# Gate and up units of the last 1040 tokens cut to other widths, and the orders around sample states and transposes changed

**Trace summary.** How to read it: one execution, slowest core, us unless ns; L and a number is a source line. 1 busy time by engine, 2 the same in 40 slices (tenths; PEclk the granted TensorE clock), 3 DMA queues, 4 the chain that set the end, 5 groups by cost and what they waited for, 6 DMA issues and landing times.

```text
span 925.7 us, 13219 instructions; the slowest of 8 cores (914.2 to 925.7 us)
## 1 busy us (share of the span) xinstructions
PE 801.7 (87%) x4360; PEld 377.5 (41%) x4360; DVE 517.3 (56%) x808; ACT 323.2 (35%) x557; POOL 255.8 (28%) x335
## 2 busy tenths in 40 slices
PE   0678795977689697899999889999999999999993
PEld 0334343533235243444444344444444444444441
DVE  6597779796684636495355356422222226556563
ACT  1457473633634522553542351312112111111111
POOL 4413532353121431312133211211100004343433
PEclk9999699889888898999999999999999999999997
DMA  7997532407328736733545662599964152333211
GB/s 208 183 196 146 142 137 91 112 27 158 93 74 193 152 66 135 149 95 74 122 87 120 144 136 92 172 184 182 181 99 78 24 183 100 95 105 97 89 69 46
DMA packets 50626, 111.85 MB, mean 121 GB/s; under 512 B 7472, under 2 KB 25600, under 8 KB 50048
## 3 DMA queue, kind: packets, MB, share of 16 engines
q0 software_dynamic: 11744, 40.60, 27.8%
q1 hardware_dynamic: 33488, 65.56, 22.6%
q10 hardware_dynamic: 5328, 4.85, 1.6%
HBM read 119.05 MB, written 32.61 MB: 164 GB/s over the span
## 4 chain that ended last, share of the span: by engine, by line
PE 64%; DVE 13%; issue 7%; ACT 7%; DMA 6%; SPq 1%; POOL 1%; DVEq 0%; ACTq 0%; POOLq 0%
PE ps L928 31%; PE ps L1105 17%; PE ps L794 5%; PE ps L767 4%; PE ps L762 3%; DVE s_U L1601 2%; DMA h_d<-s_Rr 1%; DVE s_X L1542 1%; PE ps L777 1%; DMA gla_s<-s_hTf 1%; DMA g_d<-s_gst 1%; DMA s_hTf<-sg 1%; DVE s_bst L1510 1%; ACT s_hTf L1317 1%; DVE s_hTf L1762 1%
## 5 line engine op out<-in xcount | busy, mean ns | idle before, releaser
L928 PE MATMUL ps<-s_hT,s_wgu 128*128 128x512 bf16 (+1 forms) x1760 | 326.4, 342 | 19.2 <-DMA s_wgu<-wgu 5.7
L928 PEld LDWEIGHTS ps<-s_hT,s_wgu 128*128 128x128 bf16 x1760 | 146.8, 98 | 190.0 <-issue 32.6
L1105 PE MATMUL ps<-s_wd,s_gT 128*128 128x512 bf16 (+1 forms) x748 | 161.8, 379 | 1.5 <-DVE s_gT L1747 1.5
L1340 ACT ACTIVATE s_stmp<-ps 128x512 f32<-128x512 f32 (+1 forms) x110 | 56.7, 516 | 182.1 <-PE ps L928 119.8
L762 PE MATMUL ps<-s_hT,s_win 128*128 128x512 bf16 (+3 forms) x488 | 105.2, 370 | 10.6 <-DVE s_hT L1523 3.5
L1747 DVE TENSOR_TENSOR s_gT<-s_stmp,ps 128x512 bf16<-128x512 f32 (+1 forms) x73 | 38.8, 532 | 132.6 <-PE ps L928 119.6
L1105 PEld LDWEIGHTS ps<-s_wd,s_gT 128*128 128x128 bf16 (+1 forms) x748 | 72.6, 97 | 90.4 <-issue 2.5
L620 POOL DMA_DIRECT2D s_wgu<-wgu x52 | 29.3, 564 | 239.2 <-PE ps L928 163.5
L1484 ACT ACTIVATE s_dres<-s_dres,s_rs 128x512 f32<-128x512 f32 (+1 forms) x34 | 25.9, 809 | 142.1 <-POOL s_rs L740 142.1
L1747 DVE TENSOR_TENSOR s_gst<-s_stmp,ps 128x512 bf16<-128x512 f32 x37 | 25.3, 685 | 89.5 <-ACT s_stmp L1340 38.5
L762 PEld LDWEIGHTS ps<-s_hT,s_win 128*128 128x128 bf16 (+1 forms) x488 | 43.1, 101 | 65.8 <-issue 26.9
(11 more groups left out here) (163 smaller groups left out, 1003.5 us busy)
## 6 DMA issues: line engine op xcount, KB each, us to landing
s_wgu<-wgu POOLq DMA_DIRECT2D x52, 512.0 KB, 7.0
h_d<-s_Rr SPq DMA_DIRECT2D x17, 512.0 KB, 5.6
s_dres<-h_d SPq DMA_DIRECT2D x16, 512.0 KB, 3.7
y_p<-s_dres SPq DMA_DIRECT2D x32, 256.0 KB, 2.2
h_d<-s_X SPq DMA_DIRECT2D x15, 512.0 KB, 6.3
s_Rr<-h_d SPq DMA_DIRECT2D x15, 512.0 KB, 5.3
s_X<-xp SPq DMA_DIRECT2D x14, 512.0 KB, 4.7
s_wd<-wd POOLq DMA_DIRECT2D x11, 512.0 KB, 14.1
```

The costliest lines, as they stand in the source:

```text
L928: m = e.matmul(ps[:, b, 0:N], lhsT=wgu[:, x, g, k, :], rhs=hT[:, k, c0:c0 + N], start=(k == 0), stop=(k == 7))
L1105: t = e.matmul(ps[0:P, b, :], lhsT=gT[:, f, c0:c0 + P], rhs=wd[:, f, 512 * half:512 * half + 512], start=(f == 0), stop=(f == NF - 1))
L1340: e.activation(out=stmp[:, 0:N], in_=ps[:, M.bank("gu", f, t, 0), 0:N], func=AF.Silu).then_inc(*up("act_done", "ev", "gu", f, t, 0))
```

**Timings so far.**

| | us |
|---|---|
| median of 3 runs | 928.83 (928.21 to 929.6) |
| the profiled execution | 927.38 |
| span of its slowest core, 7 | 925.7 |
| spans of the eight cores | 914.2 to 925.7 |
| mean granted TensorE clock of core 7 | 0.95 of 2.4 GHz |
| TensorE matmuls busy | 801.7 (87%) |
| DVE, ACT, POOL busy | 517.3, 323.2, 255.8 |

**Task.**

```python
h = layer_norm(concat(meta, x))                      # 16 meta tokens, then 2048; samples apart
p = h @ w_in                                         # x | gate | q | k | v | output gate | low-rank a
u = causal_conv(x_lru, width 4)                      # RG-LRU group, 512 channels
h_t = a_t * h_(t-1) + sqrt(1 - a_t**2) * (i_t * u_t) # a_t = exp(-8 r_t softplus(-lam)); r, i: sigmoids of block products
y_lru = h_t * gelu(g_lru)
S_t = diag(exp(log_a_t)) S_(t-1) + k_t v_t           # GLA, 4 heads of 64 x 128
o_t = q_t S_t;  y_gla = rms_norm(o_t) * silu(g_gla)
h = layer_norm(alpha*h + concat(y_lru, y_gla) @ w_out)
h = layer_norm(alpha*h + (silu(h @ wg) * (h @ wu)) @ wd)   # d_ff = 2816, 22 slices f of 128
```

**Modification.**

1. **Widths.** The last 1040 columns, 1024 tokens and the 16 samples, become one run. For f below 4 the units t = 5, 6 have 264 columns each (before: 512 and 16); for the others t = 7, 8, 9 have 348, 346 and 346 (before: 512, 512 and 16). The samples' columns are copied by ACT behind the tokens' in hT (`hTs`), after the last gelu. A unit waits for the tiles that its columns touch (`ftiles`).
2. **Copies.** All of L = 1's transposes and those of L = 0 from tile 5 on are copied by ACT (`on_act`); `aev` goes from DVE to ACT; the first copy of v of a block goes ahead of ACT's cast.
3. **Samples.** `samp_decay(n)` goes from behind the last gelu of blocks 0 and 1 to ahead of the first; `load_S` of the second half goes right behind `load_vb(1, 0)` on SP; `samp_kv(n-1, 0)` from between the convolutions to ahead of them, `samp_kv(n-1, 1)` from behind `igate` to behind `qk(n, 1)`.
4. **DVE.** `lscan(n, 2)` and `lscan(n, 3)` go from ahead of the second tile's `mask` to behind its row sums and behind the next `mix`; `fin(1, ·)` goes a tile later.
5. **POOL.** `ytk(4n)` goes ahead of `hlast`; of block 2's weight loads 7 comes with 6, and 10, 12 and 14 get places of their own: 12 behind the `rstd` of the next input, where 11 and 12 stood together ahead of it. Load 34 is issued ahead of four waits.

```diff
@@ -302,7 +302,7 @@
         return (0, 3) if UIX[t] == 0 else (1, UO[UIX[t] - 1])
 
     def on_act(L, t):
-        return (t if L == 0 else UIX[t]) % 2 == 0
+        return L == 1 or t >= 5 or t % 2 == 0
 
     def xrows(t):
         return xp[128 * (t - 1):128 * t, :]
@@ -315,13 +315,14 @@
                 (f, 1) for f in range(7, 15)]}
     INNER = FILL[2] + FILL[3]
     FEARLY = [(f, t) for t in (1, 2) for f in range(4)]
-    FLATE = [(f, t) for f in range(4) for t in (3, 4)] + [
-        (f, t) for f in range(4, NF) for t in range(5) if (f, t) not in INNER]
+
+    FLATE = [(f, t) for f in range(4) for t in (5, 6)] + [
+        (f, t) for f in range(4, NF) for t in (1, 7, 8, 9) if (f, t) not in INNER]
     FALL = INNER + FEARLY + FLATE
     FIX = {ft: i for i, ft in enumerate(FALL)}
 
     LOADS = [[(f, 0)] for f in range(15)] + [[(f, 0), (f, 1)] for f in range(15, NF)] + [[(f, 1)] for f in range(7, 15)]
-    LOADS += [[(f, t) for t in range(5) if (f, t) not in INNER] for f in range(NF)]
+    LOADS += [[ft for ft in FEARLY + FLATE if ft[0] == f] for f in range(NF)]
     LBUF = [2 + l % 2 if l < 15 else (3, 2, 0, 1)[(l - 15) % 4] for l in range(len(LOADS))]
     LOF = {ft: l for l, us in enumerate(LOADS) for ft in us}
 
@@ -330,8 +331,8 @@
 
     def llast(l):
         return max(LOADS[l], key=lambda ft: FIX[ft])
-    LOADAT = {(2, "start"): (0, 1), (2, "r0"): (2,), (2, "r1"): (3, 4, 5), (2, "x1"): (6,), (2, "hl"): (7, 8), (2, "y0"): (9, 10),
-              (2, "y1"): (11, 12), (2, "y2"): (13, 14), (2, "y3"): (15, 16),
+    LOADAT = {(2, "start"): (0, 1), (2, "r0"): (2,), (2, "r1"): (3, 4, 5), (2, "x1"): (6, 7), (2, "hl"): (8,), (2, "y0"): (9,),
+              (2, "r2"): (10,), (2, "y1"): (11,), (2, "r3"): (12,), (2, "y2"): (13,), (2, "r4"): (14,), (2, "y3"): (15, 16),
               (3, "start"): (17, 18), (3, "r0"): (19, 20), (3, "r1"): (21, 22), (3, "x1"): (23,), (3, "hl"): (24,),
               (3, "y0"): (25, 26), (3, "y1"): (27, 28), (3, "y2"): (29, 30, 31), (3, "y3"): (32, 33)}
     FILLAT = {(2, "k"): 0, (2, "w0"): 1, (2, "g2"): 1, (2, "t0"): 1, (2, "kt"): 1, (2, "w1"): 1, (2, "b0"): 1, (2, "a1"): 1, (2, "b1"): 1,
@@ -350,7 +351,13 @@
         return fill
 
     def fcols(t):
-        return (512 * t, 512, 512 * t) if t < 4 else (ME, NS, 2048)
+
+        return (512 * t, 512) if t < 4 else (1536 + 264 * (t - 5), 264) if t < 7 else ((1024, 348), (1372, 346), (1718, 346))[t - 7]
+
+    def ftiles(t):
+
+        c0, N = fcols(t)
+        return range(c0 // 128, (min(c0 + N, TX) - 1) // 128 + 1)
     DO = list(range(0, 8)) + [16] + list(range(8, 16))
 
 
@@ -469,12 +476,12 @@
         spill_h1(0)
         load_r(3)
         load_vb(1, 0)
+        load_S(1, 0)
+        load_S(1, 1)
         spill_h(11)
         load_x(13)
-        load_S(1, 0)
         spill_h1(1)
         load_r(4)
-        load_S(1, 1)
         spill_h(12)
         load_x(14)
         spill_h1(2)
@@ -691,35 +698,40 @@
                 rstd(1, p + 1)
             xmul(n, 2)
             xmul(n, 3)
+            load_at(n, "hl")
+            ytk(4 * n)
+            load_at(n, "y0")
             for c in range(4):
                 hlast(n, c)
             if n == 3:
                 M.same(("osm", "hl"), ("hl", 3, 3))
-            load_at(n, "hl")
-            ytk(4 * n)
-            load_at(n, "y0")
             if nx:
                 rstd(0, t_of(n + 1, 2))
+            load_at(n, "r2")
+            ytk(4 * n + 1)
             if n >= 1:
                 rstd(1, p + 2)
-            ytk(4 * n + 1)
             load_at(n, "y1")
             if nx:
                 rstd(0, t_of(n + 1, 3))
+            load_at(n, "r3")
             ytk(4 * n + 2)
             load_at(n, "y2")
             if n >= 1:
                 rstd(1, p + 3)
+            load_at(n, "r4")
             ytk(4 * n + 3)
             load_at(n, "y3")
         for i in range(4):
             rstd(1, 12 + i)
+        load_f(34)
         w.wait_ge(*at("mm", "wo", 15, 1))
         w.wait_ge(*at("cast", 1, 15))
         w.wait_ge(*at("sp", 1, 15))
         w.wait_ge(*at("mm", "T", 1, 15))
         for l in range(34, len(LOADS)):
-            load_f(l)
+            if l > 34:
+                load_f(l)
             k = l - 34
             if k < 11:
                 e.dma_start(out=wd[:, 2 * k:2 * k + 2, :], in_=wd_in[:, 2 * k:2 * k + 2, :]).then_inc(*land("ld_wd", "wd", k))
@@ -917,11 +929,13 @@
             M.same(("mm", "oS", hp), ("oS", hp))
 
         def fgu(f, t):
-            c0, N, o0 = fcols(t)
+            c0, N = fcols(t)
             x = LBUF[LOF[f, t]]
             w.wait_ge(*at("wgu", LOF[f, t]))
-            for i in range(4 * t, 4 * t + 4) if t < 4 else (16,):
+            for i in ftiles(t):
                 w.wait_ge(*at("ev", "T", 1, i))
+            if c0 + N > TX:
+                w.wait_ge(*at("hTs"))
             for g in range(2):
                 b = room("gu", f, t, g)
                 for k in range(8):
...
@@ -1348,6 +1374,7 @@
         for n in range(NB):
             nx = n < 3
             p = 4 * (n - 1)
+            aev(n)
             xl(n, 0)
             zexp(n, 0)
             xl(n, 1)
@@ -1366,9 +1393,9 @@
             tanh(n, 0)
             tanh(n, 1)
             fill(n, "w0")
+            vev(4 * n)
             if nx:
                 cast(0, t_of(n + 1, 0))
-            vev(4 * n)
             if n == 3:
                 cast(1, 16)
             fill(n, "g2")
@@ -1436,16 +1463,19 @@
                         evA(0, t_of(n + 1, 1))
                     if n >= 1:
                         evA(1, p)
-                        cast(1, p + 1)
+                if (i, n) in ((2, 1), (1, 2), (1, 3)):
+                    cast(1, p + 1)
+                if i == 3 and nx:
+                    cast(0, t_of(n + 1, 2))
+            if n < 2:
+                samp_decay(n)
             if n >= 1:
                 cast(1, p + 2)
+            if n >= 1:
+                evA(1, p + 1)
             gelu(n, 0)
             square(4 * n + 3)
             fill(n, "gg0")
-            if n >= 1:
-                evA(1, p + 1)
-            if nx:
-                cast(0, t_of(n + 1, 2))
             gelu(n, 1)
             fill(n, "gg1")
             if nx:
@@ -1460,8 +1490,10 @@
                 w.wait_ge(*at("mm", "ggs"))
                 e.activation(out=smg[:].rearrange("p h j -> p (h j)"), in_=ps[:, M.bank("ggs"), 0:64],
                              func=AF.Gelu_apprx_tanh).then_inc(*up("act_done", "ev", "ggs"))
-            if n < 2:
-                samp_decay(n)
+
+        w.wait_ge(*at("mm", "gg", 3, 3))
+        w.wait_ge(*at("ev", "T", 1, 16))
+        e.activation(out=hT[:, :, TX:TX + NS], in_=hT[:, :, ME:ME + NS], func=AF.Copy).then_inc(*up("act_done", "hTs"))
         evA(1, 10)
         cast(1, 11)
         if on_act(1, 11):
@@ -1766,9 +1789,10 @@
         for n in range(NB):
             nx = n < 3
             p = 4 * (n - 1)
-            aev(n)
             if n >= 2:
                 fin(1, p - 1)
+            if n in (1, 2):
+                samp_kv(n - 1, 0)
             if n == 2:
                 w.wait_ge(*at("ssq", 7))
                 e.memset(osq[:, 128:256], 1.0).then_inc(*up("dve_done", "ones"))
@@ -1780,8 +1804,6 @@
             cums(n, 0)
             conv(n, 1)
             cums(n, 1)
-            if n in (1, 2):
-                samp_kv(n - 1, 0)
             if n >= 2:
                 evV(1, p - 2)
             conv(n, 2)
@@ -1790,6 +1812,8 @@
             if n >= 2:
                 evV(1, p - 1)
             qk(n, 1)
+            if n in (1, 2):
+                samp_kv(n - 1, 1)
             if nx:
                 stats(0, t_of(n + 1, 0))
             fill(n, "k")
@@ -1801,8 +1825,6 @@
                 fin(1, 16)
             igate(n, 0)
             igate(n, 1)
-            if n in (1, 2):
-                samp_kv(n - 1, 1)
             fill(n, "w0")
             vev(4 * n + 1)
             if n >= 1:
@@ -1853,14 +1875,13 @@
                     fill(n, "a%d" % i)
                     mask(g)
                     statev(g)
-                if i == 0:
-                    lscan(n, 2)
-                    lscan(n, 3)
-                else:
+                if i >= 1:
                     osg(g - 1)
                     rsum(g - 1)
-                if i == 1 and n >= 1:
-                    fin(1, p + 1)
+                if i == 1:
+                    lscan(n, 2)
+                    if n >= 2:
+                        fin(1, p + 1)
                 fill(n, "b%d" % i)
                 if i == 1:
                     if nx:
@@ -1869,18 +1890,21 @@
                     if n >= 1:
                         evV(1, p)
                         mix(p + 2)
+                    lscan(n, 3)
                 if i == 2:
                     if nx:
                         fin(0, t_of(n + 1, 2))
                     ytev(g - 2)
-                    if n >= 1:
-                        fin(1, p + 2)
+                    if n == 1:
```

(3 more changed lines are left out.)

27 lines of the change are left out of this document (15 added, 12 removed).

**Effect.** Faster: a run takes 2.5% less time than it did.

| | us |
|---|---|
| before, median of 4 runs | 928.52 (927.4 to 929.6) |
| after, median of 4 runs | 904.39 (903.55 to 908.67) |
| ratio | 0.975 (95% interval 0.9716 to 0.9783) |
| profiled execution after, span of its slowest core, 4 | 905.15, 903.3 |
| spans of the eight cores after | 891.6 to 903.3 |

What follows compares the result with a forecast made beforehand. TensorE was taken as the bound, busy 801.7 of 925.7 us. Terms −10.8 (with block 0's −4.4), −3.9, −4.8, −3.6 and −5.5 sum to −28.6: 927.38 to 898.8, plus 1.45 for the median, 900 us; range 886 to 916.

Steps and rivals of the forecast that it cites:

- The likeliest case: Whole kernel: the summed forecast of 900 us, own range 893 to 907, chance 0.53.
- the rival that gives the widths nothing: Tail: by the Trainium skill's matmul rule the re-cut gains 0 and the time is 905; chance 1 in 25.
- signs set for being wrong: Profile after: conv(2,0) past 233, loads 7.31 apart, load 12 in time, or an unnamed TensorE wait over 2 us.
- Block 0, −4.4: Block 0 and step into block 1: samp_o(0) 4.4 us sooner, from mask, copy of v, samp_kv(0,0) and aev.
- Into block 2, −6.4 beyond the head start: Step into block 2: conv(2,0) at 227.4 instead of 238.16, −10.8 us, which contains block 0's −4.4.
- the head start: The 4.4 us by which samp_o(0) was to come sooner, carried into the step to block 2.
- the +4.6 at osg(7): DVE at block 1's end: 4.6 us lost because osg(7)'s square follows a 4.80 us decay on ACT.
- The first rival: ACT takes the gap's place: decay's 4.8 stays on the path into block 2, block 2's −4.8 fails; 910, chance 0.23.
- To samp_o(1), −3.9: From conv(2,0) to samp_o(1): 3.9 us less, from samp_kv(1,0), a copy and shorter waits; ends 0 and −5.
- Block 2, −4.8: Block 2's weight loads and unit (13,0): −7.2, +1.7, −0.9, +5.9 and −4.3 sum to −4.8 us; ends −12 and +2.
- Block 3 and the tail, −9.1: Block 3's waits for copies go, −3.6 us; the last units' narrower matmuls cost less, −5.5 us.
- weaker end: Tail: the low end of its range, −2 us, with cost strictly per column at 56/128 ns.

**Why the prediction was right, and where it was wrong.**

The likeliest case came true in its sign, its order of size (−24 for −28) and its place: conv(2,0) bound by DVE, unit (7,0) without its wait of 5.66, loads 7.05 apart, unit (13,0) and the last zproj without theirs. It was too good by 4 to 5 us, and the steps were further off than the sum: one came out 3 us better than forecast, the others worse, so part of the sum's closeness is luck. That the time lies near the 905 of the rival that gives the widths nothing is chance, as the widths alone gave 6.0. Of the signs set for being wrong, two came: waits over 2 us that no term names (2.52 for ytok in block 0), and conv(2,0) past 233, at 235.37 on core 4, which however began late; counted from the first silu and set on the old trace's scale it is at 232, where the forecast had 227.4. By the steps of the prediction:

- **Block 0, −4.4, measured −1.1.** This step failed. It took the wait for the mask as a saving of 2.6. The wait did fall, from 6.17 to 3.53, and came back as 1.71 and 2.52 for ytok; with the scans put back the first gelu moves by 0.4. The first decay costs 2.0 at the gelu. The text allowed it 1.2 to 3.6, but the sum took 1.1, less than the least of these. At samp_o(0) it costs nothing: with the decay late the first convolution is 1.4 sooner, and from there to samp_o(0) it is 29.4 instead of 28.2. For the copy of v ahead of the cast, given −1, these two leave about −0.4 at the gelu; it was not tried apart. The piece on samp_kv(0,0), 2.4 into the wait for XL, was right: from the first convolution to samp_o(0) 28.2 us instead of 30.5.
- **Into block 2, −6.4 beyond the head start, measured −5.1.** Right in size, with one cause wrong: the +4.6 at osg(7) is there as 4.62, but stays without the decay. It is the cast and the copy that ACT now makes ahead of its gelu, behind a LayerNorm of DVE. The first rival, decays in ACT's way, falls with that for this kernel.
- **To samp_o(1), −3.9, measured −6.9.** The term was too small. The samples' part, taken as 2.4, gave 4.2 when alone (38.8 to 34.6); the other 2.7 come with the copies, for which the sum had 0.6 and 0.9 of shorter waits: the output product's wait fell from 3.05 (at 257.30 in the trace before) to 1.13.
- **Block 2, −4.8, measured −2.4.** Units (7,0) and (13,0) lost their waits as forecast, though the 5.66 of core 7 was among the longest at unit (7,0): the eight cores had 0.4 to 6.0. Load 9 costs nothing, for +1.7. Load 12 costs 1.94 and 1.7 at a granted clock of 0.68 in that unit, for +5.9. Load 11 was the miss: forecast 0.9 better, its wait rose from 5.00 to 7.86. It stands on POOL behind ytk(9) and an rstd, which wait for DVE, while TensorE came to the unit sooner. Load 11 alone moved gives back 5.9 by block 3 and 4.7 at the end. Taken together the new places of the loads show no gain: the kernel with samples and copies and without them goes through this block in 116.4 us, the changed kernel in 118.9, or in 116.4 with the scans put back.
- **Block 3 and the tail, −9.1, measured −7.7.** The tail's −5.5 holds by its distance (7.05) and in the run with widths alone (−4.4 to −6.0). Its weaker end, cost at 56/128 ns a column, comes out as −1.2 by the prediction's own figures and not as −2. The wait for the last cast, taken as hidden, rose from 2.39 to 3.57, and block 3 gave 2 to 3 for 3.6. The rule of the Trainium skill, "TensorE: Matmul & The Clock Gate", section "Back-to-back issue gap", which has 81 ns for 128 columns and 131 for 512, would put 260 columns at about 98 ns (an estimate, on a straight line between its two figures) and the gain of the widths at nothing; the traces have 110.9 ns and 0.25 us a slice, so they don't agree with it. What the same section gives for an isolated matmul at the full clock, N/2.4 + 2.5 ns, is 110.8 at 260 columns, and with that this stream agrees.

**What to carry to other kernels.**

A wait at one engine is only worth its length if the engine that ends it has less to do in all; moving its work behind the wait gave the next waits about the same length here. Moves of work to another engine have to be judged after the other moves: the copies alone gained nothing, and with the samples' load and decay out of the way they gave 10 us. After any change that makes the bound engine earlier, look again at every load issued from a queue that waits for slower engines: here one load's place was worth another 5 us beside the 24. And a wait that a new order takes away is no gain by itself: the one at unit (7,0) went, and as much came back four units later.

**What the runs showed of the hardware.**

A TensorE matmul in a stream of weight load and matmul costs a straight line in its columns from 128 to 512 (56, 110.9 and 147 ns at 128, 260 and about 347, 216 at 512), and one of 16 columns costs 25 ns instead of 9. The copy of 128 x 1024 transposed values from PSUM takes ACT 1.02 us a piece and DVE 0.68, so the move makes the work longer; here it gained nothing alone and 10 us beside the samples' moves.
